# Both context blocks ahead of the first gather, instead of one ahead and one beside it

## Chip, core and metric

The kernel runs on one NeuronCore of a Trainium2 chip. The metric is the device time of one execution in microseconds (us); the median over the runs is what is compared.

## What is computed

Two layers of a transformer-like block over 512 latent tokens and 256 context tokens, 1024 channels, all in float32. In each layer both streams are normed and modulated, go through one input projection, and from it come grouped-query attention (8 query heads, 2 key heads of 64), a gated MLP over chunks of 128 tokens, and a convolution of 31 taps. The three are joined by one output projection. Latent tokens attend to latent and context keys; context tokens attend to the 256 context keys alone, and are needed in the first layer only as far as the second layer's keys and values go. The channel mixer picks, for each token and each of 8 heads, 16 experts out of 16384, and reads one row of `peer_u` and one of `peer_v` (4 KB each) for each:

```
o_ctx = gqa_attend(q_c, k_c, v_c)
y_ctx = token_mixers(p_ctx, o_ctx, *mix_params)          # ... @ w_out
x_ctx = layer_norm(ALPHA * x_ctx + cg1 * y_ctx, ln1_g[l], ln1_b[l])
f_ctx = peer_ffn(modulate(x_ctx, csh2, csc2), peer_w_q[l], ...)
# peer_ffn, for a block of 128 tokens:
q = xb @ w_q;  s = q . sub_keys                          # 8 heads x 2 halves x 128 keys
s_top, i_top = top_k(s, 16);  best, pos = top_k(sums of the two halves, 16)
act = gelu(u_tab[experts] . xb);  out = sum(gate * act * v_tab[experts])
```

## The kernel before, in words

Tokens are handled in blocks of 128: latent blocks 0 to 3, context blocks 4 and 5. Layer 0 has six blocks of experts, taken in the order of their *places*: places 0 and 1 are the context blocks 4 and 5, places 2 to 5 the latent ones. Layer 1 has the four latent places.

Work outside the expert gathers is cut into **stages**. Each engine has a generator for each kind of stage that does one step (a *slot*) per call: M modulation vectors (line 1049 on PE, 1386 on DVE), L small weights, I input projection (line 1091), T taps of the convolution (line 1496), C the rest of the convolution (lines 1152 to 1166 on PE), K sub-keys, D attention (`attention`: scores at line 1197, transposes at 1205, values at 1218 on PE; row maximum at 1539 and 1540, reciprocal at 1544 on DVE; exponential at 874, scaling at 880 and copies through line 720 on ACT), F output projection with both norms (`mixed`: line 1242 on PE, 1563 and 1564 on DVE, statistics and norms at 1370 to 1372 and 1569 to 1580, transposes at 1254), G queries and the 16 best keys of each half (`queried`: line 1273 and 1281 on PE, 1609 to 1613 on DVE). D takes one head of one block per slot plus 6 slots to drain; F takes one 256-column piece of one block per slot; G takes two of the 16 half-heads per slot for one block (10 slots), and one half-head of both blocks per slot for two (18 slots).

Two tables order them. `FRONT[layer]` is what runs before the layer's first gather; stages in an inner tuple advance together, slot by slot. `BESIDE[layer]` is what runs beside the gathers. After the front every engine meets at `phase_end`. Then `PRE` slots of the beside list run at once, `AHEAD` = 2 heads get their expert indices (`best_experts`, lines 1670 to 1686 on DVE; line 1686 writes the indices that POOL waits for), with one more slot behind each, and the loop over heads starts: 48 heads in layer 0 (8 for each place). Each head has eight *eighths*. In each, DVE does two products (line 1700: one gathered row of `peer_u` per token times the token, summed), PE from the fourth head on (`LAG` = 3) the sums of two gathered rows of `peer_v` (line 1323), and then every engine takes one slot of the beside list. A fourth number on a stage is its pace: 0.4 lets 0.4 eighths pass without a slot for each slot taken. `W` waits until a head is reached.

POOL issues the gathers: for a head 16 of `peer_u` (line 681) into a ring of 6 buffers and 16 of `peer_v` (line 695) into a ring of 8, each 512 KB; in the first three heads only those of `peer_u`. SP issues the weights in the order of the stages, each chunk 1 MB, into two buffers `w2` (in layer 0's front four buffers `wpre`); it waits for the chunk's last reader before it loads the next over it. The loop over a stage's chunks is

```
for c in range(s.chunks()):
    ...
    chunk(s, c)
```

and F has 4 chunks of `w_out`, G has 8 of `peer_w_q`, I has 7 of `w_in`, whatever the number of blocks in the stage.

Of the kernel before, what the change touches and what calls it, by code (L numbers as in the profile page):

```python
# [11 lines left out]
P = 128  # L12
D = 1024
# [30 lines left out]
MG = 4  # L44
UR, VR = 6, 8
EIGHTH = TOPK // 8
AHEAD = 2
# [4 lines left out]
PAIRS = PH // 2  # L52
WP = 4
BLOCKS = [NB, NLAT]
PRE = 3
CHUNKS = ("kv", "q0", "q1", "u", "gv", "a", "g")

FRONT = [[(("K", 0, ()), ("M", 0, (0, 2 * MG))), (("L", 0, ()), ("I", 0, (4, 5))), (("D", 0, (4,)), ("M", 0, (2 * MG, 5 * MG)), ("T", 0, (4, 5))),
          (("C", 0, (4, 5)), ("M", 0, (5 * MG, 6 * MG))), ("F", 0, (0,))],
         [(("I", 1, (3,)), ("K", 1, ())), ("D", 1, (0,)), ("F", 1, (0,))]]
BESIDE = [[("G", 0, (0,)), ("D", 0, (5,)), ("F", 0, (1,)), ("G", 0, (1,), 0.4), ("I", 0, (0, 1, 2, 3)), (("D", 0, (0,)), ("T", 0, (0, 1, 2, 3))),
           ("C", 0, (0, 1, 2, 3)), ("P", 0, (2,)), ("F", 0, (2,)), ("G", 0, (2,)), ("D", 0, (1, 2, 3)), ("W", 0, (18,)), ("F", 0, (3, 4, 5)),
           ("G", 0, (3, 4, 5)), ("M", 1, (0, 6 * MG), 3), ("L", 1, ()), ("I", 1, (4, 5)), ("W", 0, (45,)), ("I", 1, (0, 1, 2)), ("T", 1, (0, 1)), ("C", 1, (0, 1))],
          [("G", 1, (0,)), ("R", 1, (3,)), (("D", 1, (1,)), ("T", 1, (2, 3))), ("C", 1, (2, 3)), ("F", 1, (1,)), ("G", 1, (1,), 0.5), ("D", 1, (2, 3), 0.5),
           ("F", 1, (2, 3), 0.3), ("G", 1, (2, 3))]]
# [119 lines left out]
def program():  # L189

    base, every, chunks = {}, [], 0

    def one(spec, front):
        nonlocal chunks
        s = Stage(*spec[:3], spec[3] if len(spec) > 3 else 0, front, dict(base))
        s.chunk = chunks
        chunks += s.chunks()
        for name, count in s.gives.items():
            base[name] = base.get(name, 0) + count
        every.append(s)  # L200
        return s

    def part(specs, front):
        return [tuple(one(x, front) for x in spec) if isinstance(spec[0], tuple) else one(spec, front) for spec in specs]

    front, beside = [], []
    for layer in range(DEPTH):
        front.append(part(FRONT[layer], True))
        beside.append(part(BESIDE[layer], False))
    return every, front, beside, base  # L210
# [26 lines left out]
def build(nc, a, rope_cos, rope_sin, out, debug=None):  # L237
    with ExitStack() as ctx:
# [6 lines left out]
        every, front, beside, _ = program()  # L245
# [172 lines left out]
        def phase_end(eng, n):  # L418
            eng.drain().then_inc(s_phase, 1)
            eng.wait_ge(s_phase, ENGINES * n)  # L420
# [20 lines left out]
        def chunk_at(s, c):  # L441
            kind, _, slot, _ = place_of[(s.chunk, c)]
            return {"pre": wpre, "up": upre}[kind][slot] if kind != "w2" else w2[:, slot, :, :]
# [17 lines left out]
        def staged(parts, table, clock):  # L461

            for part in parts:
                group = [table[s.kind](s) for s in (part if isinstance(part, tuple) else (part,)) if s.kind != "W"]
                if not isinstance(part, tuple) and part.kind == "W":
                    while clock[0] < part.members[0]:
                        yield
                credit, pace = 0, (part[0] if isinstance(part, tuple) else part).pace
                while group:
                    left = []  # L470
                    for slot in group:
                        if next(slot, "end") != "end":
                            left.append(slot)
                    group = left
                    if group:
                        yield
                        credit += pace
                        while credit >= 1:
                            credit -= 1
                            yield  # L480
# [235 lines left out]
        def _(act):  # L716
# [232 lines left out]
            for layer in range(DEPTH):  # L949
# [41 lines left out]
                    root_of(sd[:, t:t + 1], mv[:, t, 1:2], "l_root")  # L991

                extra = staged(beside[layer], table, clock)
                for _ in range(PRE):
                    next(extra, None)
                for g in range(AHEAD):
                    gates(g)
# [21 lines left out]
        def _(pe):  # L1019
# [283 lines left out]
            for layer in range(DEPTH):  # L1303
                clock = [0]
                for _ in staged(front[layer], table, clock):
                    pass
                phase_end(pe, 2 * layer + 1)
                heads = PH * BLOCKS[layer]

                def sums(g, eighth):  # L1310

                    pair, half = divmod(g, 2)
                    pe.wait_ge(*S.at(layer, "g_e", g + 1))
                    i2, c0 = 4 * half + eighth // 2, 2 * (eighth % 2)
                    slots = []
                    for c in (c0, c0 + 1):
                        n = SLOTS * NB * layer + g * TOPK + 4 * (eighth // 2) + c
                        pe.wait_ge(s_v[n % VR], 16 * (n // VR + 1))
                        slots.append((c, n % VR))
                    for j in range(2):  # L1320
                        for c, slot in slots:
                            i = 8 * c + i2
                            mm = pe.matmul(PS[WIN * c:WIN * (c + 1), j, :], spread[:, i * WIN:(i + 1) * WIN], vring[:, slot, j * 512:(j + 1) * 512],  # L1323
                                           start=(pair % PAIRS == 0 and i2 == 0), stop=(pair % PAIRS == PAIRS - 1 and i2 == 7), skip_group_check=True)
                            if j == 1:
                                mm.then_inc(S["g_vd"], 1)

                def reorder(p):

                    for j in range(2):  # L1330
                        pe.wait_ge(*S.at(layer, "g_y", 2 * (p + 1)))
                        pe.matmul(PS[:, j, :], order4[:, :], H2[:, p % H2S, j * 512:(j + 1) * 512], start=True, stop=True).then_inc(S["g_yp"], 1)

                extra = staged(beside[layer], table, clock)
                for _ in range(PRE + AHEAD):
                    next(extra, None)
                for g in range(heads + LAG):
                    clock[0] = g
                    if g >= LAG + PH and g % PH == LAG:
                        pe.wait_ge(*S.at(layer, "g_yq", 2 * ((g - LAG) // PH)))  # L1340
                    for eighth in range(8):
                        if g >= LAG:
                            sums(g - LAG, eighth)
                        next(extra, None)
                    if g >= LAG and (g - LAG) % PH == PH - 1:
                        reorder((g - LAG) // PH)
                for _ in extra:
                    pass
                phase_end(pe, 2 * layer + 2)

        @block.vector
        def _(dve):
# [280 lines left out]
            for layer in range(DEPTH):  # L1633
# [101 lines left out]
                    dve.wait_ge(*S.at(layer, "ep", p + 1))  # L1735

                extra = staged(beside[layer], table, clock)
                for _ in range(PRE):
                    next(extra, None)
                for g in range(AHEAD):  # L1740
                    best_experts(g)
# [62 lines left out]
```

## Time and profile before

| | us |
|---|---|
| median of 3 runs | 4279.79 |
| lowest, highest | 4277.95, 4297.93 |
| the profiled execution | 4308.42 |
| its span, first to last instruction | 4306.3 |
| PE busy | 2859.2 (66%) |
| DVE busy | 2859.5 (66%) |
| POOL busy | 2861.3 (66%) |
| ACT busy | 824.8 (19%) |
| DMA, mean over the span | 358 GB/s, 1542.95 MB |
| granted TensorE clock, mean | 0.808 of full |

No engine is busy for more than two thirds. In the page's 40 slices the DMA engines' share stands at nine tenths or more in all but a few slices: the first ones, before the first gather, and those around 2600 us, where layer 1 has its own front. Layer 0's gathers run from about 205 to about 2590 us, layer 1's from about 2700 us to the end.

### The profile page before, as it was taken

What the parts mean: (1) busy time and instruction counts of PE and PEld (TensorE: products, weight loads), DVE (VectorE), ACT (ScalarE), POOL (GpSimd) and SP (SyncE); (2) the same over time, 40 slices, a digit from 0 to 9 for tenths busy, and PEclk for the clock granted to TensorE, in tenths of its full rate; (3) what the DMA queues carried; (4) which work ended last, traced back from release to release, by engine and by line L of the source; (5) the groups of instructions that cost most, each with busy time, mean ns of one, the idle gap of its engine ahead of it and who ended that gap; (6) DMA issues with size and microseconds to landing.
All of it is one profiled execution on the core that took longest, in us unless ns stands there. A gap on an engine that the chain in (4) does not pass through costs nothing. (4 is left out here: it accounts for less than half of the span.)

```text
span 4306.3 us, 38136 instructions
## 1 busy us (share of the span) xinstructions
PE 2859.2 (66%) x11866; PEld 1301.4 (30%) x11866; DVE 2859.5 (66%) x6975; ACT 824.8 (19%) x1948; POOL 2861.3 (66%) x2575
## 2 busy tenths in 40 slices
PE   7756797569878655555555876666687775555556
PEld 5434463244433211111111434533443331111111
DVE  1697779678689865566666633796776885655651
ACT  3221333215311010010211313131141110100100
POOL 0055678757777777777777660366677767777775
PEclk8867898789989877778777987867799877777768
DMA  7789999999999999999999981889999999999998
GB/s 237 253 293 392 366 396 351 367 382 370 390 366 402 391 409 409 409 409 409 394 386 376 351 338 54 273 276 387 396 384 393 392 357 361 380 385 376 371 368 329
DMA packets 535879, 1542.95 MB, mean 358 GB/s; under 512 B 78326, under 2 KB 188640, under 8 KB 535680
## 3 DMA queue, kind: packets, MB, share of 16 engines
q0 software_dynamic: 369568, 1345.63, 81.5%
q1 hardware_dynamic: 166112, 194.89, 13.3%
q8 instruction: 98, 1.61, 0.2%
q14 instruction: 101, 0.83, 0.0%
HBM read 1538.18 MB, written 2.16 MB: 358 GB/s over the span
## 5 line engine op out<-in xcount | busy, mean ns | idle before, releaser
L1323 PE MATMUL PS<-arena,spread 128*32 128x512 f32 x5120 | 1573.9, 758 | 1031.5 <-DMA arena<-in_peer_v_dram,turned_i 1026.9
L1700 DVE CUSTOM_DVE_ANT_0 arena<-arena,H2V 128x1024 f32<-128x1024 f32 x1280 | 1546.2, 1223 | 868.1 <-DMA arena<-in_peer_u_dram,lists 857.7
L681 POOL DMA_INDIRECT arena<-in_peer_u_dram,lists x1280 | 1411.2, 1103 | 854.4 <-issue 366.5
L695 POOL DMA_INDIRECT arena<-in_peer_v_dram,turned_i x1280 | 1442.8, 1127 | 535.7 <-issue 347.1
L1323 PEld LDWEIGHTS PS<-arena,spread 128*32 128x32 f32 x5120 | 316.9, 126 | 2085.8 <-issue 2047.2
L1273 PE MATMUL PS<-hTl,arena 128*128 128x128 f32 (+2 forms) x1280 | 259.6, 367 | 58.5 <-DMA arena<-in_peer_w_q_dram 56.9
L720 ACT ACTIVATE arena<-PS 128x128 f32<-128x128 f32 (+3 forms) x246 | 113.1, 460 | 772.7 <-PE PS L1273 572.4
L1273 PEld LDWEIGHTS PS<-hTl,arena 128*128 128x128 f32 x1280 | 206.8, 218 | 103.5 <-DMA arena<-in_peer_w_q_dram 60.6
L1091 PE MATMUL PS<-arena 128*128 128x256 f32 x784 | 194.4, 406 | 33.6 <-DMA arena<-in_w_in_dram 20.3
L720 ACT ACTIVATE spread<-turned_w 32x16 f32<-32x16 f32 x320 | 72.1, 225 | 705.0 <-DVE turned_w L1716 663.7
L1091 PEld LDWEIGHTS PS<-arena 128*128 128x128 f32 x784 | 156.6, 204 | 78.6 <-issue 34.0
L1242 PE MATMUL PS<-arena,hTl 128*128 128x256 f32 x512 | 127.8, 407 | 26.9 <-DMA arena<-in_w_out_dram 25.9
L1218 PE MATMUL PS<-arena,Vb 128*64 128x128 f32 x832 | 121.5, 300 | 35.3 <-ACT arena L720 12.5
L1197 PE MATMUL PS<-kT,hTl 64*128 64x512 f32 (+1 forms) x256 | 119.1, 594 | 20.0 <-ACT arena L874 16.8
L1218 PEld LDWEIGHTS PS<-arena,Vb 128*64 128x64 f32 x832 | 100.5, 150 | 96.0 <-ACT arena L720 58.1
L1242 PEld LDWEIGHTS PS<-arena,hTl 128*128 128x128 f32 x512 | 101.8, 204 | 69.3 <-DMA arena<-in_w_out_dram 31.2
L1496 DVE SCALAR_TENSOR_TENSOR arena<-cin,cols,arena 128x256 f32<-128x256 f32 (+1 forms) x240 | 114.1, 544 | 0.1
L1049 PE MATMUL PS<-arena,cond 128*2 128x256 f32 x768 | 98.8, 466 | 18.7 <-DMA arena<-in_w_mod_dram 10.4
L874 ACT ACTIVATE arena<-PS,tiny 128x768 f32<-128x768 f32 (+1 forms) x80 | 65.2, 815 | 228.5 <-DVE tiny L1540 228.2
L1700 DVE DVE_READ_ACCUMULATOR2_ANT lists<- 128x1 f32 x1280 | 104.7, 82 | 0.0
L1273 PE MATMUL PS<-H2V,arena 128*128 128x128 f32 x512 | 79.6, 329 | 33.7 <-DMA arena<-in_peer_w_q_dram 32.2
L1539 DVE TENSOR_REDUCE tiny<-PS 128x1 f32<-128x768 f32 (+1 forms) x80 | 67.8, 847 | 49.1 <-PE PS L1197 48.2
(170 smaller groups left out, 2661.7 us busy)
## 6 DMA issues: line engine op xcount, KB each, us to landing
arena<-in_peer_w_q_dram SPq DMA_DIRECT2D x56, 1024.0 KB, 16.6
arena<-in_w_mod_dram SPq DMA_DIRECT2D x48, 1024.0 KB, 9.2
arena<-in_w_out_dram SPq DMA_DIRECT2D x28, 1024.0 KB, 16.4
arena<-in_w_in_dram SPq DMA_DIRECT2D x21, 1024.0 KB, 11.3
arena<-in_peer_u_dram,lists POOLq DMA_INDIRECT x1280, 7.8
arena<-in_peer_v_dram,turned_i POOLq DMA_INDIRECT x1280, 7.7
arena<-modd SPq DMA_DIRECT2D x21, 512.0 KB, 13.3
arena<-in_w_in_dram SPq DMA_DIRECT2D x32, 256.0 KB, 9.2
```

Of the source, the lines that this page charges most:

```text
L681: pool.indirect_dma_start(uring[:, slot, :], None, a["peer_u"], bass.IndirectOffsetOnAxis(ap=idx[:, column:column + 1], axis=0)).then_inc( ...
L695: pool.indirect_dma_start(vring[:, slot, :], None, a["peer_v"], bass.IndirectOffsetOnAxis(ap=turned_i[:, pair % TKS, i:i + 1], axis=0)).th ...
L720: return act.activation(dst, src, ACT.Copy)
L1049: mm = pe.matmul(PS[streams(q), bank0 + g % 2, 0:BW], cond[:, :, 2 * part + k], w[:, k, q * BW:(q + 1) * BW], start=(part == 0 and k == 0) ...
L1091: mm = pe.matmul(PS[:, 2 + f % 4, 0:BW], hin(s, k, j), w[:, k, :], start=(k == 0), stop=(k == KD - 1))
L1197: mm = pe.matmul(PS[:, 2 + 2 * (u % 2) + part, 0:end - at], q, kT[g * HD:(g + 1) * HD, at:end], start=True, stop=True)
L1218: mm = pe.matmul(PS[(h % 2) * HD:(h % 2 + 1) * HD, 3 + 2 * (u % 2), 256:256 + P], Vb[:, kb, g * HD:(g + 1) * HD], probsT[:, u % 2, k * P:( ...
L1242: mm = pe.matmul(PS[:, 2 + f % 4, 0:BW], hT(k, t), w[:, k, :], start=(k == 0), stop=(k == KD - 1))
L1273: mm = pe.matmul(PS[:, 2 + hp % 2, 0:n * P], w[:, k, (hp % 2) * P:(hp % 2 + 1) * P], tokens(k), start=(k == 0), stop=(k == KD - 1))
L1323: mm = pe.matmul(PS[WIN * c:WIN * (c + 1), j, :], spread[:, i * WIN:(i + 1) * WIN], vring[:, slot, j * 512:(j + 1) * 512], start=(pair % P ...
L1496: ins = dve.scalar_tensor_tensor(acc, src, wcol, acc, ALU.mult, ALU.add)
L1700: dve.tensor_tensor_reduce(uring[:, n % UR, :], uring[:, n % UR, :], x, 1.0, 0.0, ALU.mult, ALU.add, actv[:, col:col + 1]).then_inc(S["g_u ...
```

## The change

The tables and `PRE`. The second context block's attention (`D 0 (5,)`), output projection (`F 0 (1,)`) and queries (`G 0 (1,)`, at pace 0.4) leave the beside list. D and F of the front now have both blocks as members, the first G of the beside list too, and `PRE` is 6 for layer 0 in place of 3. G of place 2 gets a pace of 0.7. Layer 1's tables stay.

```diff
--- before.py
+++ after.py
@@ -52,18 +52,18 @@
 PAIRS = PH // 2
 WP = 4
 BLOCKS = [NB, NLAT]
-PRE = 3
+PRE = [6, 3]
 CHUNKS = ("kv", "q0", "q1", "u", "gv", "a", "g")
 
 
 
 
 
-FRONT = [[(("K", 0, ()), ("M", 0, (0, 2 * MG))), (("L", 0, ()), ("I", 0, (4, 5))), (("D", 0, (4,)), ("M", 0, (2 * MG, 5 * MG)), ("T", 0, (4, 5))),
-          (("C", 0, (4, 5)), ("M", 0, (5 * MG, 6 * MG))), ("F", 0, (0,))],
+FRONT = [[(("K", 0, ()), ("M", 0, (0, 2 * MG))), (("L", 0, ()), ("I", 0, (4, 5))), (("D", 0, (4, 5)), ("M", 0, (2 * MG, 5 * MG)), ("T", 0, (4, 5))),
+          (("C", 0, (4, 5)), ("M", 0, (5 * MG, 6 * MG))), ("F", 0, (0, 1))],
          [(("I", 1, (3,)), ("K", 1, ())), ("D", 1, (0,)), ("F", 1, (0,))]]
-BESIDE = [[("G", 0, (0,)), ("D", 0, (5,)), ("F", 0, (1,)), ("G", 0, (1,), 0.4), ("I", 0, (0, 1, 2, 3)), (("D", 0, (0,)), ("T", 0, (0, 1, 2, 3))),
-           ("C", 0, (0, 1, 2, 3)), ("P", 0, (2,)), ("F", 0, (2,)), ("G", 0, (2,)), ("D", 0, (1, 2, 3)), ("W", 0, (18,)), ("F", 0, (3, 4, 5)),
+BESIDE = [[("G", 0, (0, 1)), ("I", 0, (0, 1, 2, 3)), (("D", 0, (0,)), ("T", 0, (0, 1, 2, 3))),
+           ("C", 0, (0, 1, 2, 3)), ("P", 0, (2,)), ("F", 0, (2,)), ("G", 0, (2,), 0.7), ("D", 0, (1, 2, 3)), ("W", 0, (18,)), ("F", 0, (3, 4, 5)),
            ("G", 0, (3, 4, 5)), ("M", 1, (0, 6 * MG), 3), ("L", 1, ()), ("I", 1, (4, 5)), ("W", 0, (45,)), ("I", 1, (0, 1, 2)), ("T", 1, (0, 1)), ("C", 1, (0, 1))],
           [("G", 1, (0,)), ("R", 1, (3,)), (("D", 1, (1,)), ("T", 1, (2, 3))), ("C", 1, (2, 3)), ("F", 1, (1,)), ("G", 1, (1,), 0.5), ("D", 1, (2, 3), 0.5),
            ("F", 1, (2, 3), 0.3), ("G", 1, (2, 3))]]
@@ -991,7 +991,7 @@
                     root_of(sd[:, t:t + 1], mv[:, t, 1:2], "l_root")
 
                 extra = staged(beside[layer], table, clock)
-                for _ in range(PRE):
+                for _ in range(PRE[layer]):
                     next(extra, None)
                 for g in range(AHEAD):
                     gates(g)
@@ -1332,7 +1332,7 @@
                         pe.matmul(PS[:, j, :], order4[:, :], H2[:, p % H2S, j * 512:(j + 1) * 512], start=True, stop=True).then_inc(S["g_yp"], 1)
 
                 extra = staged(beside[layer], table, clock)
-                for _ in range(PRE + AHEAD):
+                for _ in range(PRE[layer] + AHEAD):
                     next(extra, None)
                 for g in range(heads + LAG):
                     clock[0] = g
@@ -1735,7 +1735,7 @@
                     dve.wait_ge(*S.at(layer, "ep", p + 1))
 
                 extra = staged(beside[layer], table, clock)
-                for _ in range(PRE):
+                for _ in range(PRE[layer]):
                     next(extra, None)
                 for g in range(AHEAD):
                     best_experts(g)
```

PE at the end of the front's attention, before (1049 is the modulation beside it, 1152 the convolution that follows; each row is a run of the same instruction; the trace has two records for each float32 matmul, so its counts are twice these):

```order
L1205 MATMUL PS<-ident,arena 128x128 x2
L1049 MATMUL PS<-arena,cond 2x256 x8
L1218 MATMUL PS<-arena,Vb 64x128 x2
L1205 MATMUL PS<-ident,arena 128x128 x2
L1049 MATMUL PS<-arena,cond 2x256 x8
L1218 MATMUL PS<-arena,Vb 64x128 x2
L1049 MATMUL PS<-arena,cond 2x256 x8
L1152 MATMUL PS<-ident,arena 128x128 x2
```

PE at the same place, with the change:

```order
L1205 MATMUL PS<-ident,arena 128x128 x2
L1197 MATMUL PS<-kT,H2V 128x256
L1218 MATMUL PS<-arena,Vb 64x128 x2
L1205 MATMUL PS<-ident,arena 128x128 x2
L1197 MATMUL PS<-kT,H2V 128x256
L1218 MATMUL PS<-arena,Vb 64x128 x2
L1205 MATMUL PS<-ident,arena 128x128 x2
L1197 MATMUL PS<-kT,H2V 128x256
L1218 MATMUL PS<-arena,Vb 64x128 x2
L1205 MATMUL PS<-ident,arena 128x128 x2
L1197 MATMUL PS<-kT,H2V 128x256
L1218 MATMUL PS<-arena,Vb 64x128 x2
```

The second block's eight heads stand between the last modulation step and the convolution; each brings a row of line 1197, 1205 and 1218. They stood before behind the queries of the first block, beside the first gathers.

PE from the output projection to the first query steps, before:

```order
L1242 MATMUL PS<-arena,H2V 128x256 x32
L1254 MATMUL PS<-ident,H2V 128x128 x8
L1273 MATMUL PS<-H2V,arena 128x128 x16
L1281 MATMUL PS<-skT,arena 128x128 x2
L1273 MATMUL PS<-H2V,arena 128x128 x16
L1281 MATMUL PS<-skT,arena 128x128 x2
```

and with the change:

```order
L1242 MATMUL PS<-arena,H2V 128x256 x64
L1254 MATMUL PS<-ident,H2V 128x128 x16
L1273 MATMUL PS<-H2V,arena 128x256 x8
L1281 MATMUL PS<-skT,arena 128x128 x2
L1273 MATMUL PS<-H2V,arena 128x256 x8
L1281 MATMUL PS<-skT,arena 128x128 x2
```

The projection has 64 matmuls in one run in place of 32, two blocks are transposed, and each half-head's queries are 8 matmuls of 256 columns in place of 16 matmuls of 128 for two half-heads.

SP, the weights behind the front's first projection, before:

```order
L531 DMA arena<-in_w_out_dram 128x8x256 x2
L561 DMA modd<-hTl 2x256 x4
L531 DMA arena<-in_peer_w_q_dram 128x8x256 x8
L531 DMA arena<-in_w_out_dram 128x8x256 x4
L531 DMA arena<-in_peer_w_q_dram 128x8x256 x8
L528 DMA arena<-in_w_in_dram 128x8x256
```

and with the change:

```order
L531 DMA arena<-in_w_out_dram 128x8x256 x2
L561 DMA modd<-hTl 2x256 x4
L531 DMA arena<-in_peer_w_q_dram 128x8x256 x8
L528 DMA arena<-in_w_in_dram 128x8x256
```

The four chunks of `w_out` and the eight of `peer_w_q` for the second block alone are gone; all that follows moves up.

## Rows read from the trace of the kernel before

**Rows 1.** Windows: us; busy PE, PEld, DVE, ACT, POOL; PEclk, DMA share, GB/s
```profile
204.70:328.00 123.30, 65.43 (x293) 49.59 (x291) 111.50 (x326) 26.49 (x74) 71.63 (x59) 0.67 0.87 301
445.00:650.00 205.00, 182.99 (x812) 111.94 (x814) 157.33 (x406) 75.40 (x233) 148.36 (x139) 0.94 1.02 386
650.00:800.00 150.00, 99.97 (x398) 38.01 (x394) 135.04 (x283) 49.92 (x95) 120.83 (x96) 0.82 0.95 344
1500.00:2000.00 500.00, 267.61 (x1038) 61.10 (x1034) 302.73 (x636) 53.46 (x116) 382.06 (x347) 0.77 1.03 409
328.00:2480.00 2152.00, 1475.98 (x6156) 650.55 (x6156) 1537.39 (x3706) 436.63 (x1053) 1575.98 (x1428) 0.83 1.01 386
```

**Rows 2.** Waits of POOL, 200 to 2600 us: us in total, times, longest
```profile
POOL arena L681 <- DVE lists L1686: 166.4, 1, 166.4
```

**Rows 3.** Windows of line 1700 on DVE alone (busy, instructions, PEclk, DMA share, GB/s)
```profile
204.70:328.00 123.30, 56.88 (x96) 0.67 0.87 301
328.00:1000.00 672.00, 247.82 (x413) 0.85 1.00 375
1500.00:2000.00 500.00, 212.40 (x347) 0.77 1.03 409
```

**Rows 4.** Timeline of DVE in attention: start us, us, instruction
```profile
111.25 2.44 DVE L1496 SCALAR_TENSOR_TENSOR arena<-cin,cols,arena 128x256 f32<-128x256 f32 x6
...
114.21 2.45 DVE L1496 SCALAR_TENSOR_TENSOR arena<-cin,cols,arena 128x256 f32<-128x256 f32 x6
```

**Rows 5.** Timeline of PE in the front's attention
```profile
115.54 0.65 PE L1218 MATMUL PS<-arena,Vb 128*64 128x128 f32 x4 [1.19 <-ACT arena L720]
116.12 0.44 PE L1205 MATMUL PS<-ident,arena 128*128 128x128 f32 x2
116.49 0.70 PE L1197 MATMUL PS<-kT,H2V 64*128 64x256 f32 x2
```

**Rows 6.** Timeline of ACT in the front's attention
```profile
117.21 0.47 ACT L874 ACTIVATE arena<-PS,tiny 128x256 f32<-128x256 f32 x1 [1.72 <-DVE tiny L1540]
...
117.67 0.50 ACT L880 ACTIVATE arena<-arena,tiny 128x256 f32<-128x256 f32 x1
118.07 0.37 ACT L720 ACTIVATE arena<-PS 128x256 f32<-128x256 f32 x1
```

**Rows 7.** Waits of PE, 141 to 160 us
```profile
PE PS L1049 <- DMA arena<-in_w_mod_dram: 3.8, 4, 1.9
```

**Rows 8.** Timeline of PE, projection and first query step
```profile
160.24 14.05 PE L1242 MATMUL PS<-arena,H2V 128*128 128x256 f32 x64 [1.22 <-ACT H2V L848]
...
188.37 5.76 PE L1273 MATMUL PS<-H2V,arena 128*128 128x128 f32 x32 [1.46 <-ACTq L419]
```

**Rows 9.** Timeline of DVE, end of the front and first head
```profile
174.40 0.42 DVE L1563 TENSOR_TENSOR arena<-PS,arena 128x256 f32<-128x256 f32 x1 [2.57 <-PE PS L1242]
...
183.59 1.28 DVE L1580 SCALAR_TENSOR_TENSOR H2V<-H2V,rstd,arena 128x1024 f32<-128x1024 f32 x1
194.45 0.30 DVE L1609 MAX8 H2V<-PS 128x8 f32<-128x128 f32 x1 [9.57 <-PE PS L1281]
...
198.16 0.42 DVE L1670 TENSOR_TENSOR work<-H2V 128x256 f32<-128x256 f32 x1
...
204.65 0.17 DVE L1686 TENSOR_TENSOR lists<-work 128x16 uint32<-128x16 f32 x1
...
219.06 1.22 DVE L1700 CUSTOM_DVE_ANT_0 arena<-arena,H2V 128x1024 f32<-128x1024 f32 x1
```

**Rows 10.** Timeline of PE, layer 1, queries for two blocks
```profile
3398.63 0.71 PE L1281 MATMUL PS<-skT,arena 128*128 128x128 f32 x4
3399.18 3.62 PE L1273 MATMUL PS<-hTl,arena 128*128 128x256 f32 x16
```

**Rows 11.** Timeline of DVE, sixth pair of products of head 0
```profile
252.61 1.22 DVE L1700 CUSTOM_DVE_ANT_0 arena<-arena,H2V 128x1024 f32<-128x1024 f32 x1
```

**Rows 12.** Timeline of SP: start of the first issue, us to the last
```profile
232.24 74.00 SPq L531 DMA_DIRECT2D arena<-in_w_out_dram  x4
323.10 95.67 SPq L531 DMA_DIRECT2D arena<-in_peer_w_q_dram  x8
```

**Rows 13.** DMA queues, 328 to 460 us: packets, MB, share of 16 engines
```profile
q0 software_dynamic: 11041, 40.21, 77.7%
q1 hardware_dynamic: 13427, 10.39, 24.6%
```

**Rows 14.** Timeline of PE beside gathers
```profile
265.32 1.22 PE L1197 MATMUL PS<-kT,H2V 64*128 64x256 f32 x2
```

## Prediction

> **What bounds the kernel now.** I read three views in turn. First the windows by stage. In the long middle of layer 0 (1500 to 2000 us) no engine is full, DVE 303 of 500 us and PE 268, but the DMA share is 1.03 and 409 GB/s move: there the gathers' bytes set the pace [rows 1]. Over 328 to 2480 us the share is still 1.01. Only two stretches of layer 0 fall below: 204.7 to 328 us, with a share of 0.87 and DVE busy 111.5 of 123.3 us, and 650 to 800 us, the taps, with 0.95 and DVE 135 of 150 us [rows 1]. Second, POOL's waits: before the first gather it waits 166.4 us for the first indices from DVE [rows 2], so whatever comes ahead of them delays layer 0's 768 gathers of each table, and nothing behind can run ahead. Third, the pace of the products on DVE, two instructions each: 96 instructions, so 48 products or three heads, by 328 us; 206 products in the 672 us after that; 173 in 500 us in the middle, 0.347 per us [rows 3]. So there are three phases: a front in which nothing is gathered, a ramp of three heads bound by DVE, and the rest, bound by DMA. The change makes the first longer, puts other work in the second, and takes bytes out of the third.
>
> **First term, the delay of the first gather.**
>
> Attention. Eight slots are added. A slot of the front's attention takes 2.96 us with taps on DVE, six of them from 111.25 to 114.21 us [rows 4]. The taps last 12 slots and the modulation 13, so the added slots (14 to 21) run without either. PE then has values, transposes and scores, 115.54 to about 117.2, 1.65 us [rows 5]; ACT has exponential, scaling and copy, 117.21 to 118.44, 1.2 us, and one copy more [rows 6]. The chain scores, maximum, exponential, transpose spans two slots, about 4 us. The bounds are 1.65 us (PE alone) and 2.96 us (as now), 13 and 24 us for eight. I take 2.2 us, nearest to half the chain: 18 us.
>
> Convolution. PE now waits 3.8 us for the last chunks of `w_mod` there [rows 7]; eight slots later they have landed. I take 3 us off, bounds 0 and 4.
>
> Output projection. The pieces double: 64 records in 14.05 us become 128, so 14 us more [rows 8]. Behind the last piece one block's norms take DVE from 174.40 to 184.87, 10.5 us, 9.6 of it not the piece itself [rows 9]; the second block's follow the first's, as slots and engine order have it. Sum 23.6 us; bounds 20 (if part hides behind pieces) and 26.
>
> Queries to the first index. Now 188.37 to 204.65 us, 16.3 us [rows 8, 9]. With the change four half-heads of both blocks come first. PE needs 5.8 us for the first (as many columns as the 5.76 us row [rows 8]), then 3.62 and 0.71 us for each [rows 10], some 20 us; DVE then 3.7 us for the last half-head, which is 194.45 to 198.16 now, and 6.7 us for the index as before [rows 9]. That is 30.4 us, 14 more; bounds 12 and 20.
>
> The first term is 18 - 3 + 23.6 + 14 = 53 us (41 to 70).
>
> **Second term, the ramp.** From the first index to the 48th product it now takes 123.3 us. With the change: 14.4 us to the first product, the same work as between 204.65 and 219.06 us [rows 9]. Then ten slots of G, each with 3.7 us of best keys behind two products; DVE works them back to back, five of them in 219.06 to 252.61 us now, 6.7 us each [rows 9, 11]: 67 us. PE needs 4.4 us for one of them and hides. Then head 3 is 14 slots away, all of them the latent input projection. Its 35 slots now run in 445 to 650 us, 5.86 us each, in which DVE is busy 157.3 us, 4.5 us each, products included [rows 1]. In a head with `peer_u` gathers alone DMA asks for less. I take 5.5 us, since the first slots hold all the statistics: 77 us. The sum is 158 us, 35 more. Bounds: slots at 6.5 and 4.5 us give 142 (19 more); PE at the low clock, below, gives 190 (32 us more than taken, 67 more than now). What the projection was hidden behind, four gathers per slot, is not there in the first three heads; that is what this term costs.
>
> **Third term, bytes saved.** Twelve chunks of 1.05 MB go, but the four of `w_out` were issued from 232 to 306 us, inside the ramp, where DMA was no bound; the eight of `peer_w_q` from 323 us on count in full [rows 12]. Some 3.5 of the 7 `w_in` chunks move up into the ramp, out of the DMA-bound phase. So 11.5 chunks leave it. From 328 to 460 us SP's queue took 24.6% of 132 us for 10.39 MB, 3.1 us for a MB, 3.3 us for a chunk; the gathers 2.55 us for a MB [rows 13]. Relief 11.5 x 3.3 = 38 us. Bounds: 10 chunks at the gathers' rate, 27 us; and 77 us, if all of the 206 products up to 1000 us went at the middle's 0.347 per us, 595 us for 672 [rows 3]. The taps' 0.95 stays, as DVE has the same taps beside the same products. G of place 2 with a pace takes 7 eighths more, hidden behind gathers: nothing, and 3 us either way.
>
> The Trainium skill has a rule that makes the relief smaller: DMA: Bandwidth & Descriptors, Anatomy of one DMA, gives the moving part of a transfer as bytes over 436 GB/s, by which estimate a chunk is 2.4 us, the relief 28 us and the whole 10 us worse. The trace does not agree (3.3 us of the queue's share), and the trace is used.
>
> **Sum.** 53 + 35 - 38 = 50 us slower. Layer 0's end and layer 1 keep their work and move as a whole; the waits `W 18` and `W 45` are by head. Against the profiled execution that is 4308.4 + 50 = 4358 us. That execution is 28.6 us (0.7%) above the median of the runs, so against the median I give 4279.8 + 50 = 4330 us. A measurement here tells about 0.5% (21 us) from no change.
>
> **Rivals.**
>
> *The ramp gives its time back (12%).* DVE's work is the same in total. If the projection leaves the DMA-bound heads and these run faster by what the ramp lost, the second term is 0: 53 - 38 = +15, 4295 us, no change. For it: the DMA share of 650 to 800 us is below the middle's. Against it: 445 to 650 us has 1.02 already [rows 1], so taking DVE work from there frees nothing.
>
> *Faster (8%).* One mechanism: the weights, not only their bytes but their bursts, hold back the heads up to 1000 us, and with the second context block's stages gone they go at the middle's pace. The relief is then 77 us; with the low ends of the other two, 39 + 14 - 77 = -24, 4256 us. It decides when front and ramp together cost less than 56 us. For it: 0.307 products per us now against 0.347 [rows 3]. Against it: I, G and F of place 2 and their chunks remain in the same heads.
>
> *PE at the low clock in the ramp (14%).* Now PE is granted 0.67 in the ramp at 65.4 us busy of 123.3 [rows 1], and scores that take 0.70 us at the high level (2.4 GHz) take 1.22 us there [rows 5, 14]. If most of the ramp is at the low level (1.2 GHz), queries and a projection piece of as many columns go from 3.62 to 6.3 us by that ratio, a G slot with its scores to 7.5 us, a projection slot with its transposes to 7.2 us: 14.4 + 75 + 101 = 190 us, 32 more than taken, 4362 us. Against it: layer 1's queries for two blocks keep PE busy and fast [rows 10]. The Trainium skill (TensorE: Matmul & The Clock Gate, What's actually happening) says the same of the two levels, half rate when idle and full when busy; the granted 0.67 agrees.
>
> **Chances.** Forecast 62%, the ramp back 12%, faster 8%, low clock 14%, else 4%. The range takes in the first rival with 7 us to spare and the third with 14 us for a first term above 53: 4288 to 4376. The second rival and the terms' outermost bounds are left out, about two in ten. Slower by over 0.5% is the forecast, the low clock and most of the rest, 0.80; within 0.5% the ramp back, 0.12; faster 0.08.
>
> **What would show it.** The first gather at 258 us in place of 205. The convolution's first transpose on PE about 18 us later, the projection as one run of about 28 us. The 48th product at about 416 us (328 + 88), DVE over nine tenths busy up to there and a DMA share near 0.6 to 0.75. From there to the end of layer 0's gathers 38 us less than now. Layer 1 the same within a few us. I am wrong if the first gather comes before 245 us, if the ramp takes less than 140 us, or if the third phase is more than 60 us shorter.

## The result, and the profile after

The change makes the kernel slower: 4340.97 us median (4326.29 to 4343.29, 4 runs) against 4288.86 us of the kernel before (4277.95 to 4299.13, 4 runs). The two medians lie 52 us apart. The ratio that is compared is 1.0097, 95% interval 1.007 to 1.0124, so 42 us slower, between 30 and 53. The profiled execution took 4342.47 us, with a span of 4340.5 us against 4306.3.

The page of the changed kernel, busy times and DMA queues:

```profile
PE 2850.8 (66%) x11610; PEld 1274.0 (29%) x11610; DVE 2863.3 (66%) x6975; ACT 820.5 (19%) x1931; POOL 2868.7 (66%) x2575
...
q0 software_dynamic: 369568, 1345.63, 80.8%
q1 hardware_dynamic: 153632, 182.31, 12.4%
```

The gathers' queue has the packets it had. The hardware queue, on which SP loads weights, moved 182.31 MB; before it was 194.89 MB, so 12.6 MB are gone, which is twelve chunks of 1.05 MB. The busy times of all engines are within 0.6% of before. The time is not in the work but in its order.

The windows of the changed kernel that answer to [rows 1]: the ramp from the first index to the 48th product, the taps, and the middle (columns as there):

```profile
255.00:414.30 159.30, 92.42 (x418) 75.64 (x418) 143.85 (x462) 45.93 (x163) 69.72 (x57) 0.81 0.72 231
560.00:700.00 140.00, 92.21 (x357) 33.81 (x355) 117.86 (x247) 44.40 (x84) 110.16 (x92) 0.79 0.94 339
1500.00:2000.00 500.00, 270.87 (x1050) 62.55 (x1052) 300.27 (x624) 48.25 (x104) 381.47 (x348) 0.77 1.03 409
```

The ramp lasts 159.3 us in place of 123.3 and moves 231 GB/s in place of 301; DVE is busy 143.9 of it, nine tenths. (The two ends differ a little: 414.3 us is the start of the 48th product, 328 us was 2.8 us behind it. From start to start the ramp goes from 120.5 to 159.3 us.) The middle moves 409 GB/s as before. The taps come some 90 us earlier and have 0.94 as they had 0.95.

POOL's wait for the first index, which answers to [rows 2]:

```profile
POOL arena L681 <- DVE lists L1686: 216.6, 1, 216.6
```

216.6 us in place of 166.4: the first gather starts 50.2 us later.

The front on PE (timeline: start us, us, instruction), which answers to [rows 5, 8, 10]:

```profile
148.78 0.62 PE L1218 MATMUL PS<-arena,Vb 128*64 128x128 f32 x4 [0.19 <-issue]
149.34 0.44 PE L1205 MATMUL PS<-ident,arena 128*128 128x128 f32 x2
149.70 0.70 PE L1197 MATMUL PS<-kT,H2V 64*128 64x256 f32 x2
150.76 0.62 PE L1218 MATMUL PS<-arena,Vb 128*64 128x128 f32 x4 [0.36 <-ACT arena L720]
...
171.81 27.86 PE L1242 MATMUL PS<-arena,H2V 128*128 128x256 f32 x128 [1.19 <-ACT H2V L848]
...
219.93 1.97 PE L1254 MATMUL PS<-ident,H2V 128*128 128x128 f32 x8 [7.63 <-DVE H2V L1580]
223.27 6.21 PE L1273 MATMUL PS<-H2V,arena 128*128 128x256 f32 x16 [1.37 <-ACTq L419]
...
230.59 3.62 PE L1273 MATMUL PS<-H2V,arena 128*128 128x256 f32 x16
```

An attention slot without taps or modulation takes 1.98 us, from 148.78 to 150.76. The output projection is one run of 27.86 us and starts at 171.81 us, 11.6 us later than before. From its start to the transposes of the second block it is 48.1 us, where it was 24.7 to the only block's.

The same on DVE, which answers to [rows 9, 11]; the last row is the end of the tenth slot of queries:

```profile
199.79 0.42 DVE L1563 TENSOR_TENSOR arena<-PS,arena 128x256 f32<-128x256 f32 x1 [2.57 <-PE PS L1242]
...
218.59 1.29 DVE L1580 SCALAR_TENSOR_TENSOR H2V<-H2V,rstd,arena 128x1024 f32<-128x1024 f32 x1
...
248.49 0.42 DVE L1670 TENSOR_TENSOR work<-H2V 128x256 f32<-128x256 f32 x1
...
254.97 0.17 DVE L1686 TENSOR_TENSOR lists<-work 128x16 uint32<-128x16 f32 x1
...
269.40 1.23 DVE L1700 CUSTOM_DVE_ANT_0 arena<-arena,H2V 128x1024 f32<-128x1024 f32 x1
...
338.31 0.08 DVE L1700 DVE_READ_ACCUMULATOR2_ANT lists<- 128x1 f32 x1
```

The index is written at 254.97 us and the first product starts at 269.40. The ten slots of best keys end at 338.3 us, 68.9 us later. The 48th product starts at 414.3 us, so the 14 slots of the input projection took 76 us.

For the rest, line 1700 alone, cut at the same products in every kernel: from the first product to head 3 (its 49th), from there to head 18, from head 18 to 38, and to the end of layer 0's products. There are two instructions per product, so 96, 480, 640 and 320 instructions (48, 240, 320 and 160 products), give or take one at an edge. Heads are counted from 0. First the kernel before:

```profile
219.06:335.30 116.24, 56.88 (x97) 0.63 0.86 301
335.30:1093.30 758.00, 287.50 (x480) 0.87 1.00 375
1093.30:2032.27 938.97, 388.92 (x641) 0.83 1.02 400
2032.27:2498.91 466.64, 196.63 (x320) 0.80 1.00 378
```

and the changed kernel:

```profile
269.40:419.94 150.54, 57.09 (x96) 0.80 0.71 228
419.94:1132.73 712.79, 290.69 (x481) 0.87 1.01 385
1132.73:2072.25 939.52, 389.44 (x640) 0.81 1.02 399
2072.25:2550.52 478.27, 196.43 (x320) 0.77 0.98 367
```

The ramp is 34.3 us longer and the stretch from head 3 to 18 is 45.2 us shorter; heads 18 to 38 differ by 0.6 us. So after head 18 the changed kernel runs about 39 us behind, and stays there for 20 heads. The last ten heads of the layer add another 11.6 us.

What left the stretch from head 3 to 18 can be read from the DMA queues (packets, MB, share of the 16 engines' time), first before, then changed:

```profile
q0 software_dynamic: 68387, 249.02, 86.0%
q1 hardware_dynamic: 36988, 34.41, 13.6%
...
q0 software_dynamic: 68274, 248.61, 90.4%
q1 hardware_dynamic: 19696, 25.17, 10.0%
```

The gathers' bytes are the same. The weights are 9.2 MB fewer, which is 8.8 chunks, and their packets took 71 us in place of 103 (10.0% of 712.8 and 13.6% of 758.0). In both kernels DMA is busy for the whole stretch. So of the 45.2 us, 32 are DMA time of weights; the gathers' packets took 7.5 us less for the same bytes, and the remaining 6 us are idle DMA time that the changed kernel does not have.

The table has all kernels of this study by the same cuts (us; "first" is the start of the first product):

| kernel | first | to head 3 | 3 to 18 | 18 to 38 | 38 to 48 | ratio to before, interval |
|---|---|---|---|---|---|---|
| before | 219.1 | 116.2 | 758.0 | 939.0 | 466.6 | |
| changed | 269.4 | 150.5 | 712.8 | 939.5 | 478.3 | 1.0097 (1.007 to 1.0124) |
| changed, again | 269.5 | 150.2 | 711.3 | 940.0 | 467.8 | 1.0078 (1.0064 to 1.0092) |
| attn | 232.0 | 141.3 | 740.5 | 936.8 | 475.6 | 1.0068 (1.0044 to 1.0092) |
| attn_proj | 254.1 | 132.0 | 734.0 | 936.2 | 471.2 | 1.0089 (1.0069 to 1.011) |
| bytes | 221.5 | 116.0 | 754.5 | 1011.5 | 467.9 | 1.0152 (1.0133 to 1.0172) |
| after_pace0 | 270.7 | 150.3 | 722.2 | 941.4 | 465.2 | 1.0137 (1.011 to 1.0164) |
| wait3 | 270.5 | 114.9 | 732.4 | 937.2 | 471.3 | 1.0064 (1.0043 to 1.0086) |
| attn_pace | 232.1 | 140.5 | 748.1 | 936.6 | 468.7 | 1.0047 (1.0034 to 1.006) |
| before_shift | 221.8 | 115.4 | 748.2 | 938.9 | 474.6 | 1.0003 (0.9989 to 1.0016) |
| before_small | 221.3 | 113.2 | 753.6 | 939.3 | 461.8 | 0.9989 (0.9965 to 1.0013) |

### The profile page after: what moved, and what is told of

It is laid out like the page before. It is cut to its first block and busy times, and to the rows that moved or that the text cites. A ratio compares the mean times of both kernels' runs of the same rounds, so it can differ in the third digit from the quotient of the medians.

```text
span 4340.5 us, 37519 instructions
## 1 busy us (share of the span) xinstructions
PE 2850.8 (66%) x11610; PEld 1274.0 (29%) x11610; DVE 2863.3 (66%) x6975; ACT 820.5 (19%) x1931; POOL 2868.7 (66%) x2575
## 3 DMA queue, kind: packets, MB, share of 16 engines
q1 hardware_dynamic: 153632, 182.31, 12.4%
## 5 line engine op out<-in xcount | busy, mean ns | idle before, releaser
L1323 PE MATMUL PS<-arena,spread 128*32 128x512 f32 x5120 | 1596.4, 764 | 1107.8 <-DMA arena<-in_peer_v_dram,turned_i 1101.0
L681 POOL DMA_INDIRECT arena<-in_peer_u_dram,lists x1280 | 1427.9, 1116 | 938.1 <-issue 360.9
L720 ACT ACTIVATE arena<-PS 128x256 f32<-128x256 f32 (+3 forms) x230 | 110.5, 481 | 714.9 <-PE PS L1273 524.1
L1218 PE MATMUL PS<-arena,Vb 128*64 128x128 f32 x832 | 119.2, 296 | 32.9 <-ACT hTl L720 15.8
L1049 PE MATMUL PS<-arena,cond 128*2 128x256 f32 x768 | 100.3, 470 | 15.3 <-ACT order L720 8.4
L964 ACT ACTIVATE lists<-lists 128x16 f32<-128x16 f32 x80 | 17.2, 216 | 469.9 <-DVE lists L1700 469.4
```

The costliest lines, as they stand in the source:

```text
L681: pool.indirect_dma_start(uring[:, slot, :], None, a["peer_u"], bass.IndirectOffsetOnAxis(ap=idx[:, column:column + 1], axis=0)).then_inc( ...
L720: return act.activation(dst, src, ACT.Copy)
L964: act.activation(gel[:, h * TOPK:(h + 1) * TOPK], actv[:, h * TOPK:(h + 1) * TOPK], ACT.Gelu_apprx_tanh).then_inc(S["g_gel"], 1)
L1218: mm = pe.matmul(PS[(h % 2) * HD:(h % 2 + 1) * HD, 3 + 2 * (u % 2), 256:256 + P], Vb[:, kb, g * HD:(g + 1) * HD], probsT[:, u % 2, k * P:( ...
```

## The experiments

The theory is that of the prediction: a front that delays the first gather, a ramp of three heads bound by DVE, and a phase bound by the bytes of gathers and weights. The rival is that the ramp is no bound of its own, so that only the front's delay and the saved bytes count. The diffs of the tables show only the parts of their lines that differ; the rest of each line is left out.

### One part: the attention alone

```diff
-(("D", 0, (4,)), ("M", 0, (2 * MG, 5 * MG)), ("T", 0, (4, 5)))
+(("D", 0, (4, 5)), ("M", 0, (2 * MG, 5 * MG)), ("T", 0, (4, 5)))
-BESIDE = [[("G", 0, (0,)), ("D", 0, (5,)), ("F", 0, (1,)), ("G", 0, (1,), 0.4),
+BESIDE = [[("G", 0, (0,)), ("F", 0, (1,)), ("G", 0, (1,), 0.4),
```

> One part alone: only the attention of the second context block moves into the front; its projection and queries stay beside the gathers. Three-phase theory (front, ramp of three heads bound by DVE, rest bound by DMA): first product about 12 us later than before (the projection starts 11.6 us later in the full change), the 48th product about 38 us later, since best keys of the second block now fall in the first three heads, and 21 us back after that, as six or seven of its peer_w_q chunks are loaded in the ramp: about 18 us slower than before, ratio 1.004. Rival, the ramp is not bound by DVE but by its weights and gathers: the 48th product only 12 us late, and 5 to 12 us slower in all.

Measured: 4318.4 us, ratio 1.0068 (1.0044 to 1.0092). Line 1700 by the cuts:

```profile
231.98:373.31 141.33, 56.93 (x96) 0.72 0.85 296
373.31:1113.76 740.45, 290.11 (x481) 0.88 1.00 377
```

The first product comes 12.9 us later, as expected. The ramp is 25.1 us longer than before (forecast 26), though less work lies ahead of the gathers than in the changed kernel: with the attention gone from heads 0 and 1, the second block's projection moves into them, and its best keys begin in head 2. Heads 3 to 18 give 17.6 us back (forecast 21). At head 18 the kernel is 20.5 us behind, against the forecast of 18. The rival wanted the 48th product only 12 us late, and it is 41.6 us late (366.8 for 325.2): the ramp costs by itself. DVE is not all of it: in head 1 (278.1 to 324.2 us) it is busy 35.3 of 46.1 us and waits 9.8 us for the projection on PE, which waits 8.7 us for a chunk of `w_out`. The whole ratio is 29 us and the medians differ by 23, above the forecast; 9 us of that are in heads 38 to 48, on which more below.

### Two parts: attention and output projection

```diff
-(("D", 0, (4,)), ("M", 0, (2 * MG, 5 * MG)), ("T", 0, (4, 5)))
+(("D", 0, (4, 5)), ("M", 0, (2 * MG, 5 * MG)), ("T", 0, (4, 5)))
-("F", 0, (0,))
+("F", 0, (0, 1))
-BESIDE = [[("G", 0, (0,)), ("D", 0, (5,)), ("F", 0, (1,)), ("G", 0, (1,), 0.4),
+BESIDE = [[("G", 0, (0,)), ("G", 0, (1,), 0.4),
```

> Two parts: attention and output projection of both context blocks in the front, the queries still one block at a time beside the gathers (all eight peer_w_q chunks loaded twice). Three-phase theory: first product 35 us later than before, the 48th about 69 us, 29 us back afterwards, since the second block's chunks are all loaded in the ramp: about 40 us slower, ratio 1.009, the same as the full change within 10 us. Rival, the 12 saved chunks are what the full change gets back: 8 of them are here again, so 26 us worse than the full change, ratio 1.016.

Measured: 4329.97 us, ratio 1.0089 (1.0069 to 1.011), as expected and inside the changed kernel's interval.

```profile
254.12:386.13 132.01, 56.85 (x96) 0.70 0.87 294
386.13:1120.13 734.00, 288.85 (x481) 0.87 1.00 379
```

The first product is 35.0 us late (forecast 35). The ramp is only 15.8 us longer, and heads 3 to 18 give back 24.0 (forecast 29). By the 48th product, which starts at 382.9 us where it was 325.2, the kernel is 57.7 us late and not 69: I had overpriced this ramp by 11 us, and no run says which of its slots were shorter. The second block's chunks, loaded again but in the ramp, do not show in the total, so the rival, which wanted 1.016, is out. Together the two runs split the front's 50.3 us: attention 12.9, projection 22.1, queries of two blocks 15.3.

### The price of a chunk by itself

```diff
+                    if s.layer:
+                        more = a["peer_w_q"][0][:, (c % QC) * BW:(c % QC + 1) * BW].rearrange("(k p) n -> p k n", p=P)
+                        sp.dma_start(dst, more).then_inc(s_more, 16)
+                        sp.wait_ge(s_more, 16 * (c + 1))
                     sp.dma_start(flat_dst, w[:, 2 * part:2 * part + 2, :]).then_inc(ready, 16)
```

> The kernel before with one addition: each of the 24 w_mod chunks of layer 1 (stage M, heads 26 to 38, with three idle slots per chunk) is preceded by a load of a 1 MB chunk of peer_w_q into the same buffer, which nobody reads. It adds 25 MB and no work of any other engine. If the long phase is bound by the DMA engines at the rate of the rows before (3.3 us a chunk), 79 us slower, ratio 1.018, spread over heads 26 to 38. At 436 GB/s 58 us, ratio 1.013. If the gathers are bound by their rings and not by bytes, under 15 us, no change.

Measured: 4359.71 us, ratio 1.0152 (1.0133 to 1.0172). Line 1700 (here line 1705) from head 18 to 38 and after:

```profile
1092.00:2103.50 1011.50, 389.77 (x640) 0.77 1.02 395
2103.50:2571.39 467.89, 196.57 (x320) 0.77 1.00 377
```

The stretch that holds the 24 loads takes 1011.5 us in place of 939.0, the others stay within 4 us. That is 72.5 us, 3.0 us for a chunk, with a DMA share of 1.02. The weights' queue in this stretch, before and with the loads:

```profile
q1 hardware_dynamic: 17704, 38.32, 10.7%
...
q1 hardware_dynamic: 42664, 63.49, 17.1%
```

Its packets took 100.5 us of DMA time before and 173.0 now, 72.5 us more, which is the whole loss. No work was added on another engine; SP now waits for each added load to land, but PE waits for no chunk of `w_mod` in the stretch, so no late weight is behind the loss. DVE's wait for rows of `peer_u` grows from 247.0 to 318.3 us. The phase is bound by DMA, and a chunk of `peer_w_q` costs 3.0 us there. By the run times alone the price is less sharp: the medians differ by 64.5 us, 2.7 us a chunk, and the interval of the ratio, 57 to 74 us, allows 2.4 to 3.1. The forecast took 3.3. The Trainium skill (DMA: Bandwidth & Descriptors, Anatomy of one DMA) gives the moving part of a transfer on the software queue as bytes over 436 GB/s, by which estimate a chunk is 2.4 us; the profile's 3.0 us is more. 1.05 MB in 3.0 us is about 350 GB/s.

### The pace of place 2's queries

```diff
-("F", 0, (2,)), ("G", 0, (2,), 0.7), ("D", 0, (1, 2, 3)),
+("F", 0, (2,)), ("G", 0, (2,)), ("D", 0, (1, 2, 3)),
```

> The changed kernel with the pace 0.7 of place 2's queries taken back to none. Theory: the pace hides 3.7 us of best keys per slot behind gathers; without it ten slots of 7 us in place of 5.8 cost about 12 us between heads 10 and 12, so 12 us slower than the changed kernel, ratio to before 1.0125 to 1.013. Rival, the pace is worth nothing: the same as the changed kernel within 4 us, ratio 1.010.

Measured: 4349.77 us, ratio 1.0137 (1.011 to 1.0164).

```profile
270.65:420.92 150.27, 57.09 (x97) 0.81 0.72 227
420.92:1143.14 722.22, 291.07 (x480) 0.88 1.00 379
```

The ramp is the changed kernel's, 150.3 us. Heads 3 to 18 take 722.2 us in place of 712.8, so 9.4 us, or 10.9 against the second profile of the changed kernel. The forecast was 12, and the ratio 1.0125 to 1.013. With no pace the kernel gets back 35.8 us of the 758.0 before, and its weights' queue has the changed kernel's bytes. The pace explains the other 9.4 of the changed kernel's 45.2.

The reason is not the one that the expectation gives, DVE's time for the best keys. The loss lies in heads 10 to 12, 158 us in place of 145 (4 of the 13 us come back in the heads behind), where the weights of these queries are loaded, and it comes with an idle DVE. The windows 840 to 855 us, without the pace and then with it, and the waits of the kernel without it from 835 to 857 us:

```profile
840.00:855.00 15.00, 11.20 (x57) 6.43 (x57) 4.00 (x17) 5.82 (x11) 3.62 (x4) 0.88 0.61 203
...
840.00:855.00 15.00, 9.34 (x54) 7.38 (x52) 12.17 (x37) 1.39 (x7) 6.85 (x7) 0.77 1.04 394
```

```profile
POOL arena L695 <- PE PS L1323: 15.1, 2, 14.8
DVE H2V L1609 <- PE PS L1281: 13.5, 1, 13.5
PE PS L1273 <- DMA arena<-in_peer_w_q_dram: 6.5, 1, 6.5
```

PE stands 6.5 us for a chunk of `peer_w_q` that has to come through DMA engines already full with gathers. What PE does behind it, the scores for DVE and the sums of `peer_v` rows at line 1323, comes late, so DVE waits 13.5 us, POOL finds no free `peer_v` buffer for 14.8 us and issues nothing, and DMA falls to a share of 0.61. With idle slots between the query slots the share is 1.04 in the same window.

### The input projection held back until head 3

```diff
-BESIDE = [[("G", 0, (0, 1)), ("I", 0, (0, 1, 2, 3)),
+BESIDE = [[("G", 0, (0, 1)), ("W", 0, (3,)), ("I", 0, (0, 1, 2, 3)),
```

> The changed kernel, with the latent input projection held back until head 3 begins, so that it runs beside four gathers per slot as before. Three-phase theory: the 14 ramp slots that held it fall from 76 us in all to 46 (DVE 3.2 us, DMA 3.3 us a slot), the 48th product comes 30 us sooner than in the changed kernel, and 3.5 chunks of w_in at 3 us return to the third phase: 20 us faster than the changed kernel, about 1.005 of before. Rival, the ramp pays for best keys alone and the projection only moves: no gain, 1.010 to 1.012.

Measured: 4328.02 us, ratio 1.0064 (1.0043 to 1.0086), beside 4334.82 us of the changed kernel on the same chip.

```profile
270.53:385.38 114.85, 56.82 (x96) 0.66 0.76 251
385.38:1117.76 732.38, 289.27 (x480) 0.86 1.01 381
```

The ramp falls by 35.6 us to 114.9, less than the kernel before has, and the 48th product comes 31.8 us sooner, where 30 were expected: projection slots in heads without `peer_v` gathers cost what was counted. But heads 3 to 18 grow by 19.6 us (21.0 against the second profile) where I expected 10.5. At head 18 the kernel is 13 to 15 us ahead of the changed one, not 20, and in the medians 7, with intervals that overlap, so the runs do not show it to be faster. The queues from head 3 to 18 tell where the 19.6 us are:

```profile
q0 software_dynamic: 69030, 251.37, 89.7%
q1 hardware_dynamic: 24896, 27.27, 10.6%
```

The weights take 77.6 us of DMA time, 6.3 more than in the changed kernel. The gathers take 656.9 us, 12.5 more, and some 7 of these are 2.8 MB that the changed kernel's longer ramp had already moved. So more than half of what the projection costs in the ramp, 19.6 of 35.6 us, is paid in the DMA-bound heads instead when it is held back.

### The pace with the attention alone

```diff
 # on top of attn
-("F", 0, (2,)), ("G", 0, (2,)), ("D", 0, (1, 2, 3)),
+("F", 0, (2,)), ("G", 0, (2,), 0.7), ("D", 0, (1, 2, 3)),
```

> Attention alone in the front (as in the run attn), plus the pace of 0.7 on place 2's queries, for which the slots freed by the moved attention leave room. If the pace is worth 12 us by itself, as the changed kernel without it says, this is 12 us faster than attn: 1.004 of before. If the pace only works together with the other moves, it is as attn, 1.007.

Measured: 4319.46 us, ratio 1.0047 (1.0034 to 1.006), against 1.0068 for attn. By the cuts heads 3 to 18 take 748.1 us, 7.6 more than attn. But the two kernels are the same program up to head 12, and the 96th product already starts 8.5 us later, at 519.7 us for 511.2; from there to the 289th product it is 1.6 us faster, 600.9 for 602.5. The ratios favour it by 9 us, with intervals that overlap, but the profiles put only part of them into the paced heads. From head 12 to 15, where these queries stand, it is 4.7 us faster (149.6 for 154.3 us), and POOL's waits for PE's line 1323 fall from 33.6 us (835 to 930 us in attn) to 8.4 us (847 to 950 us), as the stall of the run above has it; from head 15 to 18 it is 3.1 us slower again. Inconclusive: that the pace alone is worth 12 us here is not shown.

### Slots moved in the kernel before

```diff
-("F", 0, (1,)), ("G", 0, (1,), 0.4), ("I", 0, (0, 1, 2, 3)),
+("F", 0, (1,)), ("G", 0, (1,)), ("I", 0, (0, 1, 2, 3)),
-("P", 0, (2,)), ("F", 0, (2,)), ("G", 0, (2,)),
+("F", 0, (2,)), ("G", 0, (2,), 0.6),
```

> The kernel before with slots moved between stages: the second block's queries at no pace (4 eighths less), the two idle slots ahead of place 2's projection gone, place 2's queries at pace 0.6 (6 eighths more). Nothing is moved into the front and no byte is saved. If a paced query stage is worth 10 us wherever it stands, the first loss and the second gain cancel to within 5 us: 1.000. If the second block's queries in heads 3 to 5 need no pace, up to 10 us faster, 0.998.

Measured: 4299.42 us, ratio 1.0003 (0.9989 to 1.0016). Up to head 5 the missing pace costs 15 us (the 80th product starts at 444.1 us, 429.2 before), and by head 18 the whole is 7.9 us ahead. The two edits nearly cancel, as expected, and what is left is not to be told from the noise.

The last one keeps the first pace and uses only the two idle slots:

```diff
-("P", 0, (2,)), ("F", 0, (2,)), ("G", 0, (2,)),
+("F", 0, (2,)), ("G", 0, (2,), 0.3),
```

> The kernel before, with place 2's queries at pace 0.3 (3 eighths more) in place of the two idle slots ahead of its projection. Heads 13 to 15 take 61 us each in before, 14 us more than the middle; if pacing is what they lack, 3 to 6 us faster, ratio 0.999; if not, 1.000. A gain beyond the noise of the runs (0.1%) would be a version that beats both.

Measured: 4287.05 us against 4289.61, ratio 0.9989 (0.9965 to 1.0013).

```profile
334.53:1088.13 753.60, 287.52 (x481) 0.87 1.01 379
```

Heads 3 to 18 are 4.4 us shorter than before, in the forecast's 3 to 6, and the ratio points the same way; the interval includes no change. No version here is shown to beat the kernel before.

### The changed kernel again

> The changed kernel once more, beside the others on one chip. Its ratio should fall into 1.007 to 1.0124 again; its profile tells how much of the 12 us that layer 0's last eight heads lost against before (time of the products 640 to 768) is chance: if chance, it is gone or has another sign here; if it belongs to the change, it is 10 us or more again.

Measured: 4334.82 us, ratio 1.0078 (1.0064 to 1.0092).

```profile
419.72:1131.06 711.34, 290.71 (x481) 0.88 1.01 385
...
2071.04:2538.86 467.82, 196.61 (x320) 0.78 0.99 374
```

Up to head 40 the second profile repeats the first within 2 us. The last stretch takes 467.8 us in place of 478.3, so of the 11.6 us that the first profile lost there 10.5 are chance. All kernels of this study lie between 461.8 and 478.3 us there; they have nearly the same work in these heads, with side work up to a head earlier or later. Layer 1 has the same spread. From the end of layer 0's products to the end of the span it is 1807.4 us in the profile of before (4306.3 - 2498.9), 1790.0 and 1794.3 in those of the changed kernel, and 1781.3 in attn, for the same program.

## Why the prediction was right, step by step

*First term.* Forecast 53 us, measured 50.3 at the first product. Attention less the convolution's wait: forecast 15, measured 11.6 at the start of the projection. A slot without taps took 1.98 us, between the 1.65 of PE alone and the 2.2 taken. Output projection: forecast 23.6, measured 48.1 - 24.7 = 23.4. Queries: forecast 14, measured 31.7 (223.27 to 254.97 us) for 16.3, so 15.4. PE's first step took 6.2 us, not 5.8, and each later one 4.64 us, 0.3 more than counted: between queries and key scores PE waits 0.47 us for ACT's copy.

*Second term.* Forecast 158 us from first index to 48th product, measured 159.3: ten slots at 6.7 us were 6.9, 14 slots at 5.5 us were 5.4. The DMA share in it was 0.72, in the range named. The growth was forecast at 35 us and is 34.3 by the cut at the 49th product, 38.8 by the start of the 48th. The run wait3 shows the projection's part of it. "Bound by DVE" is too strong for all of it: from 338.3 us to the 48th product DVE is busy 66 of 76 us.

*Third term.* Forecast 38 us, measured 45.2 to head 18 in the first profile and 46.7 in the second. This is the step that was mis-sized, in two ways. The pace was priced at nothing, 3 us either way, and is worth 9.4 to 10.9 us between heads 3 and 18 by the run without it. The bytes are nearly right in time, 32 us of DMA time for weights and 35.8 us in all without the pace, but by luck of two errors: 11.5 chunks were counted, and the stretch has 9.2 MB less, 8.8 chunks. It issues eight fewer loads of 1 MB and eight fewer of 256 KB, ten chunks, since two of the eight chunks of `peer_w_q` had been issued before head 3; and some 1.2 MB of modulation and norm rows moved in. At the 3.0 us of the run bytes that is 26 us; part of what left was dearer for a MB, the 256 KB loads of `w_in`, as the last section has it. "Hidden behind gathers: nothing" failed because in the kernel before nothing was hidden: there place 2's queries have no pace, PE waits 8.7 us for one chunk of `peer_w_q` up to 964.5 us, and POOL then 11.0 us for PE. I said that only two stretches of layer 0 fall below a full DMA share. A third does, 935 to 980 us, with 0.95 and 336 GB/s, and it holds the end of these queries (906 to 974 us on DVE).

*Sum.* 50.3 + 34.3 - 45.2 = 39.4 us at head 18, forecast 50, and 42 us (30 to 53) by the runs, 33 us (27 to 40) in the second comparison. The medians give 52 and 36 us. The forecast of 4330 us stood on a median of 4279.8 for the kernel before, which a fourth run moved to 4288.86; the changed kernel's median is 4340.97. The direction and its reasons held, and each of the three terms has the sign and nearly the size that was given. From the 48th product to the last of layer 0 the first profile is 37.5 us shorter than before (2136.2 for 2173.7), the forecast's 38; that is luck, as the second profile is 49.0 shorter.

*Rivals.* The low clock did not come: the ramp's granted clock was 0.81 against 0.67, and PE was busy 92.4 of its 159.3 us against 65.4 of 123.3. The faster case needed a relief of 77 us, and it was 45; its sum, 39 + 14 - 77, also took less than the low ends of the first two terms as given, 41 and 19, with which it is -17 us, within what counts as no change. The one in which the ramp gives its time back did not come: the later heads had the same gather bytes to move (248.6 MB for 249.0), and most of what they gained is weights and pace. I also gave the profiled execution of before, 28.6 us above its median, as a plain offset; the repeated profiles suggest that it lay in layer 1 and in chance, so the comparison by cuts within layer 0 was the sounder one.

## What to carry to other kernels

When a long phase is bound by the bytes of gathers, work ahead of the first gather costs its full length, and work beside it costs only its bytes, as long as its weights do not come late. Merging two blocks to load weights once pays 3 us a chunk here and must be bought for less. A stage that asks for weights faster than full DMA engines bring them stalls PE, and through PE the gathers; a few idle slots between its slots were worth 9 to 11 us, as much as three chunks. Look at the first units of a pipelined phase on their own: as long as only one of the two gathers runs, the same slot of side work that is free later is the bound. And cut two traces at the same unit of work (here, the n-th product), not at the same time: it shows in one table where time is lost and where it comes back, and which differences are chance.

## What the runs showed of the hardware

The same program took 478.3 and 467.8 us for heads 38 to 48, and layer 1, the same work in all kernels, took 1781 to 1807 us, while the 320 products between heads 18 and 38 took 936.2 to 941.4 us in the ten profiles without added loads. So chance sits in particular stretches, and a single profile can mislead there by 10 us and more.

Size of piece matters for a load beside gathers. In the kernel before, from head 3 to 18, packets of 4 KB (the gathered rows) took 170 ns each, packets of 1 KB (`w_out`, `peer_w_q` and most of `w_in`) 48 ns, and packets of 256 B (the 256 KB loads of `w_in`) 18 ns. Over 16 engines that is 2.6, 2.9 and 4.5 us for a MB. A weight load of 1.05 MB in 1 KB pieces cost the gathers 3.0 us. The gathers alone move 409 GB/s (changed kernel, 1051 to 1132 us, 33.10 MB with no weights), at which its bytes would take 2.6 us.
